# All branch gates ahead of the heads' up projection, which goes by seven block products

## The chip, the cores and the metric

One core of a Trainium2 chip. The metric is the device time of one launch in microseconds; what counts is the median of several runs. TensorE multiplies; ScalarE (ACT), VectorE (DVE) and GpSimd (POOL) prepare its operands and read its results; SyncE (SP) issues most DMAs.

## The reference

One layer of a streaming encoder over 1024 prompt tokens and 32 sample tokens, model width 1024. The part that changes is the mixer's end:

```python
z = h @ w_in                     # q | f | i | og | u | ga | gb
o = gated_norm(hgrn(q, f, i)) * silu(og)       # 8 heads of 128
y_a = o @ w_a_up                               # 1024 x 1024
y_b = (scale * groupwise(mean_w(u) - u)) @ w_b_up    # 512 x 1024
m = sigmoid(ga) * y_a + sigmoid(gb) * y_b
x = x + rmsnorm(m @ w_out, gain)
```

Before it stands a SwiGLU feed-forward layer, behind it another, then a gated per-layer embedding. Everything is float32 and must come out at nearly that precision.

## The kernel before

All tokens (T = 1056) lie in the free dimension, in G = 4 groups of N = 264 columns; features lie on the partitions. Every float32 operand is split into two float16 parts, a high and a low one, and a product is three matmuls (high x high, high x low, low x high) of 128 x 128 by 128 x 264 each.

Two kinds of product are used. `turn` (L1028) is the plain one: for each output column of 128 features and each group, all k tiles. `pair` on TensorE (L1064) computes two output columns at once by the seven block products of Strassen and Winograd: products 0 to 6, each for two halves e = 0, 1, each over 4 tiles. A chained pair adds up in PSUM: its products use banks (0,1), (2,3), (0,1), (2,3), (0,1), (0,1), (2,3); products 2, 4 and 5 go on from what is in the bank, so product 2 accumulates on product 0, and it waits until product 0 has been copied out. ACT copies products 0, 2 and 4 (`chain_copies`, L1806) and VectorE adds copies and later products (`chain_sum`, L2693, recorded as L2698).

The weights of a pair come from DRAM by SP into a ring of 16 slots. ACT scales them (`scale`, L1421, recorded as L1430). GpSimd (`pair`, L931) forms the four sums of blocks and the low parts in a fixed order: two sums, lows 0, 1, 2, a sum, lows 3, 4, the last sum, lows 5, 6 (sums L948, lows L944). ACT makes the high parts (`to_high`, L1436, recorded as L1445). The high of operand 5 is made from GpSimd's last sum, and each low follows its high. A plain unit of four weight tiles is prepared by ACT in two steps (`prep`, L1373, recorded as L1384 and L1386) and split by GpSimd (`split`, L926).

The stage "gates" has eight pairs; pair m gives column m of gA and of gB. Beside it stands "outs": in turn m the plain products of column m of both up projections (8 and 4 tiles). VectorE multiplies them by the gates and joins them into the mixed tile m, which lies in `hid`. Pair 0 has work of the last head and of the pooling around it; the pooled products "pools" (one tile each, four blocks) stand between the two products of turn 0. Then the output projection out0, out1 follows.

The order of work on each engine is written out by hand, and each engine runs its program strictly in that order. In a gate turn of ACT (`gate_turn`, L2068) it is: copies of product 0, preparation of the plain units, scaling for the next pair, copies of product 2, highs 0 and 1, copies of product 4, sigmoids of gA, high 2, sigmoid of gB (L2108), highs 3 to 6.

## Time and profile before

| | |
|---|---|
| median of 3 runs | 2333.71 us (2331.25 to 2335.29) |
| the profiled execution's own time | 2332.94 us |
| its span, first to last instruction | 2330.8 us |
| TensorE matmuls busy | 2258.5 us, 20456 instructions |
| VectorE, ACT, GpSimd busy | 1514.6, 1283.9, 1339.3 us |
| mean granted TensorE clock | 0.994 |

A time in a row is in us unless marked ns. Busy time of matmuls is pipelined, so neighbours overlap. In the rows, work, hid, ops and ring are areas of SBUF, bank is PSUM.

### The profile page before, as it was taken

What the parts mean: (1) busy time and instruction counts of PE and PEld (TensorE: products, weight loads), DVE (VectorE), ACT (ScalarE), POOL (GpSimd) and SP (SyncE); (2) the same over time, 40 slices, a digit from 0 to 9 for tenths busy, and PEclk for the clock granted to TensorE, in tenths of its full rate; (3) what the DMA queues carried; (4) which work ended last, traced back from release to release, by engine and by line L of the source; (5) the groups of instructions that cost most, each with busy time, mean ns of one, the idle gap of its engine ahead of it and who ended that gap; (6) DMA issues with size and microseconds to landing.
All of it is one profiled execution on the core that took longest, in us unless ns stands there. A gap on an engine that the chain in (4) does not pass through costs nothing.

```text
span 2330.8 us, 54611 instructions
## 1 busy us (share of the span) xinstructions
PE 2258.5 (97%) x20456; PEld 1935.7 (83%) x20456; DVE 1514.6 (65%) x2563; ACT 1283.9 (55%) x2423; POOL 1339.3 (57%) x1019
## 2 busy tenths in 40 slices
PE   8899999999998999999899999999999999999998
PEld 6788888888887888888778888877888888888786
DVE  7877767635589676667772232398687677445755
ACT  6454555433577677777563433665455455334775
POOL 2777877767614656555644543316778777677120
PEclk9999999999999999999999999999999999999999
DMA  3123222343430111111011112321232223535202
GB/s 133 50 80 103 85 88 86 129 155 115 161 107 20 41 53 45 42 48 59 24 59 41 54 63 81 112 97 37 78 105 77 86 77 93 180 123 194 70 19 75
DMA packets 155246, 195.09 MB, mean 84 GB/s; under 512 B 13168, under 2 KB 102512, under 8 KB 155120
## 3 DMA queue, kind: packets, MB, share of 16 engines
q1 hardware_dynamic: 111920, 153.59, 20.8%
q10 hardware_dynamic: 43200, 39.83, 5.2%
q8 instruction: 78, 1.28, 0.2%
q14 instruction: 48, 0.39, 0.1%
HBM read 155.49 MB, written 37.88 MB: 83 GB/s over the span
## 4 chain that ended last, share of the span: by engine, by line
PE 63%; DVE 12%; POOL 10%; ACT 6%; issue 5%; DMA 3%; SPq 1%; ACTq 0%; POOLq 0%; DVEq 0%
PE bank L1083 16%; PE bank L1086 15%; PE bank L1085 15%; POOL ring L944 5%; PE bank L1050 4%; PE bank L1052 4%; PE bank L1051 4%; DMA ring<-weights 3%; POOL ring L948 3%; DVE hid L2275 2%; DVE ops L2439 1%; DVE hid L2429 1%; DVE ops L2330 1%; DVE ops L2283 1%; POOL wtmp L948 1%
## 5 line engine op out<-in xcount | busy, mean ns | idle before, releaser
L1083 PE MATMUL bank<-ops,ring 128*128 128x264 f16 x4112 | 1139.5, 277 | 23.4 <-DVE ops L2439 8.7
L1085 PE MATMUL bank<-ops,ring 128*128 128x264 f16 x4112 | 1138.8, 277 | 0.0
L1086 PE MATMUL bank<-ops,ring 128*128 128x264 f16 x4112 | 1138.7, 277 | 0.0
L944 POOL TENSOR_TENSOR ring<-ring 128x512 f16<-128x512 f32 (+1 forms) x492 | 644.6, 1330 | 285.2 <-ACT ring L1445 285.2
L1445 ACT ACTIVATE ring<-ring 128x512 f16<-128x512 f32 (+1 forms) x492 | 286.7, 615 | 511.2 <-POOL ring L948 510.4
L1083 PEld LDWEIGHTS bank<-ops,ring 128*128 128x128 f16 x4112 | 403.6, 98 | 95.3 <-DVE ops L2439 10.3
L1086 PEld LDWEIGHTS bank<-ops,ring 128*128 128x128 f16 x4112 | 403.7, 98 | 61.7
L1085 PEld LDWEIGHTS bank<-ops,ring 128*128 128x128 f16 x4112 | 403.7, 98 | 60.4
L929 POOL TENSOR_TENSOR ring<-wtmp,ring 128x512 f16<-128x512 f32 x107 | 132.1, 1239 | 340.5 <-ACT ring L1386 339.9
L1050 PE MATMUL bank<-hid,ring 128*128 128x264 f16 x1068 | 294.9, 276 | 2.5 <-issue 1.3
L1052 PE MATMUL bank<-hid,ring 128*128 128x264 f16 x1068 | 294.8, 276 | 0.0
L1051 PE MATMUL bank<-hid,ring 128*128 128x264 f16 x1068 | 294.8, 276 | 0.0
L948 POOL TENSOR_TENSOR wtmp<-ring 128x512 f32<-128x512 f32 (+1 forms) x82 | 122.9, 1498 | 276.0 <-ACT ring L1430 275.6
L948 POOL TENSOR_TENSOR ring<-ring 128x512 f32<-128x512 f32 (+1 forms) x164 | 232.7, 1419 | 0.0
L1430 ACT ACTIVATE ring<-ring 128x512 f32<-128x512 f32 (+1 forms) x328 | 181.8, 610 | 62.7 <-DMA ring<-weights 60.6
L1050 PE MATMUL bank<-ops,ring 128*128 128x264 f16 x640 | 176.8, 276 | 9.7 <-DVE ops L2283 3.8
L1052 PE MATMUL bank<-ops,ring 128*128 128x264 f16 x640 | 176.6, 276 | 0.0
L1051 PE MATMUL bank<-ops,ring 128*128 128x264 f16 x640 | 176.6, 276 | 0.0
L1050 PEld LDWEIGHTS bank<-hid,ring 128*128 128x128 f16 x1068 | 104.5, 98 | 20.8 <-issue 1.6
L948 POOL TENSOR_TENSOR ring<-wtmp,ring 128x512 f32<-128x512 f32 (+1 forms) x82 | 114.9, 1401 | 6.4
L1051 PEld LDWEIGHTS bank<-hid,ring 128*128 128x128 f16 x1068 | 104.5, 98 | 16.9
L1810 ACT ACTIVATE work<-bank 128x264 f32<-128x264 f32 x144 | 51.3, 386 | 120.3 <-PE bank L1086 120.2
(234 smaller groups left out, 3542.4 us busy)
## 6 DMA issues: line engine op xcount, KB each, us to landing
ring<-weights SPq DMA_DIRECT2D x363, 256.0 KB, 2.8
ops<-spill SPq DMA_DIRECT2D x16, 1056.0 KB, 6.6
ring<-weights SPq DMA_DIRECT2D x120, 128.0 KB, 2.5
spill<-hid ACTq DMA_DIRECT2D x42, 264.0 KB, 3.0
spill<-hid ACTq DMA_DIRECT2D x20, 528.0 KB, 5.0
ops<-spill SPq DMA_DIRECT2D x8, 792.0 KB, 4.8
hid<-xT SPq DMA_DIRECT2D x8, 528.0 KB, 8.2
hid<-out_x ACTq DMA_DIRECT2D x8, 528.0 KB, 9.0
```

Source lines behind the costliest of these rows:

```text
L929: nc.gpsimd.tensor_tensor(low(slot), wtmp[:, u % 2, :], high(slot), ALU.subtract).then_inc(unit_ready, 1)
L944: nc.gpsimd.tensor_tensor(low(slot, kh), weight_source(name, k, kh), high(slot, kh), ALU.subtract)\
L948: nc.gpsimd.tensor_tensor(out, in0, in1, op).then_inc(wsum_ready, 1)
L1050: nc.tensor.matmul(out, whi, rhs(t, k, g, 0), start=(k == 0), stop=False)
L1051: nc.tensor.matmul(out, whi, rhs(t, k, g, 1), start=False, stop=False)
L1052: mm = nc.tensor.matmul(out, wlo, rhs(t, k, g, 0), start=False, stop=end)
L1083: nc.tensor.matmul(out, whi, xhi, start=(kk == 0 and fresh(name, k)), stop=False, skip_group_check=True)
L1085: nc.tensor.matmul(out, whi, xlo, start=False, stop=False, skip_group_check=True)
L1086: mm = nc.tensor.matmul(out, wlo, xhi, start=False, stop=end, skip_group_check=True)
L1430: nc.scalar.activation(raw(slot, kh), raw(src, kh), ACT.Copy, scale=WS).then_inc(scaled, 1)
L1445: nc.scalar.activation(high(slot, kh), weight_source(name, k, kh), ACT.Copy).then_inc(whi_ready, 1)
L1810: nc.scalar.activation(chain_copy(k, e), bank[b][:, 0:N], ACT.Copy, scale=1.0 / WS)\
```

## The change

The gates are computed first, all eight pairs one behind the other. After its sigmoid ACT stores each gate row to a DRAM tensor `gate_store` (16 rows of 128 x 1056 float32). The pooled products move between the products of gate pair 1, one block behind each of its products 0, 2, 4 and 6. During gate pairs 2 to 5 VectorE forms the block operands of the heads' outputs (`ta_add`, `ta_low`) and ACT their high parts (`ta_highs`).

The heads' up projection becomes the stage "outa", four chained pairs of two columns. Beside it stands "outb" with the plain products of the pooled branch, two columns in a turn. SP loads the four gate rows of a turn back when its pair starts (`load_gates`), and VectorE multiplies and joins. The mixed tiles now lie in `ops`, and the projection's results y in rows 8 to 15 of `hid`. The weights' stream is put in the new order. Stage "gates" has the extra landing slot of the other pair stages. The core of the diff:

```diff
     "gates": dict(pairs=KD, chained=True),
-    "outs": dict(units=3, turns=KD, ks=[KD, 4], kinds="M" * KD, banks=4, bank0=4),
+    "outa": dict(pairs=KD // 2, chained=True),
+    "outb": dict(units=2, turns=KD // 2, ks=[4, 4], kinds="M" * (KD // 2), banks=4, bank0=4),
     "out0": dict(units=6, turns=1, ks=[KD] * 3, kinds="M", banks=BANKS),
...
-BESIDE = {"outs": "gates"}
+BESIDE = {"outb": "outa"}
+MIX_UNITS = 7
...
-            return quarter(g // 2 * PRODUCTS * KH * N + g % 2 * 5 * KH * N)
+            return hidv[:, KD:2 * KD, g, :]
...
+            def load_gates(p):
+                if p == 0:
+                    b, uses = plan.product("gates", KD - 1, PRODUCTS - 1, 1)
+                    sp.wait_ge(bank_full[b], uses + 1)
+                if p >= 2:
+                    sp.wait_ge(mixed_ready, 1 + 4 * (p - 1))
+                for t in range(2):
+                    sp.wait_ge(gate_stored[t], 16 * (KD if p == 1 else 2 * p + 2))
+                for t in range(2):
+                    for n in range(2):
+                        sp.dma_start(GATE_SETS[p % 2][t][n], gate_store[4 * p + 2 * n + t])\
+                            .then_inc(gates_loaded[p % 2], 16)
...
+                if name == "outa":
+                    for p in range(s["pairs"]):
+                        load_pair(name, p, None if p else last)
+                        for u in range(units_of("outb")):
+                            load("outb", p, u,
+                                 plan.freed_by("outb", p - 1, u) if p else last.get(plan.slot("outb", u)))
+                        if p == 0:
+                            land_wait(name)
+                        load_gates(p)
...
+            def pools(t):
+                return lambda: turn("pools", 0, "M", pool_rhs, pool_ready, order=POOL_ORDER, ts=(t,))
+            def mix_rhs(t, k, g, w):
+                return hid[:, MIX0 + k, g, w * N:(w + 1) * N]
 
             pair("gates", 0, None, {(1, 1): [lambda: output_transposes(HEADS, HEADS - 1)]})
-            turn("outs", 0, "M", out_rhs, first_out_ready, ts=(0,))
-            turn("pools", 0, "M", pool_rhs, pool_ready, order=POOL_ORDER)
-            turn("outs", 0, "M", out_rhs, first_out_ready, ts=(1,))
-            with pe.Fori(1, KD) as i:
+            pair("gates", 1, None, {(0, 1): [pools(0)], (2, 1): [pools(1)], (4, 1): [pools(2)], (6, 1): [pools(3)]})
+            with pe.Fori(2, KD) as i:
                 pair("gates", i)
-                turn("outs", i, "M", out_rhs)
+            pe.wait_ge(head_ready, HEADS)
+            pe.wait_ge(ta_ready, 4 * KH)
+            pe.wait_ge(mixed_ready, 1)
+            with pe.Fori(0, KD // 2) as i:
+                pair("outa", i, rhs=ta_rhs)
+                turn("outb", i, "M", mix_rhs)
...
+            def gate_turn(m):
+                freed = product_before("gates", m)
+                last = m == KD - 1
+                high0 = first_highs("outa") if last else None
+                dst_a, dst_b = ([w[:, 0:T] for w in TMP_FIRST] if m < 2 else [gate_row(0), gate_row(1)])
+                def ahead(*ks):
+                    if last:
+                        high0(*ks)
+                    else:
+                        to_high("gates", m + 1, ks, freed)
+                def scale_next():
+                    if last:
+                        scale("outa", 0)
+                    else:
+                        scale("gates", m + 1)
+                chain_copies("gates", m, 0)
+                if m == 0:
+                    first_highs("gates")(5, 6)
+                    chain_copies("gates", m, 2)
+                    pooled_high(1)
+                    chain_copies("gates", m, 4)
+                    pooled_high(2)
+                    onorm_high(HEADS - 1, W[3])
+                    scale_next()
+                    ahead(0, 1)
+                else:
+                    if m == 1:
+                        mixed_high(0)
+                    if 3 <= m < 3 + KH:
+                        ta_highs(m - 3, 4)
+                    scale_next()
+                    chain_copies("gates", m, 2)
+                    if m == 1:
+                        mixed_high(1)
+                    ahead(0, 1)
+                    chain_copies("gates", m, 4)
+                    if m == 1:
+                        mixed_high(2)
+                    for t in range(2):
+                        act.wait_ge(gate_stored[t], 16 * m)
+                for e in range(2):
+                    b = chained("gates", m, 5, e)
+                    nc.scalar.activation(dst_a[:, (2 * e + 1) * N:(2 * e + 2) * N], bank[b][:, 0:N],
+                                         ACT.Sigmoid, scale=1.0 / WS).then_inc(bank_read[b], 1)
+                sums_read("gates", m, 1)
+                nc.scalar.activation(dst_a.rearrange("p (e s n) -> p e s n", e=2, s=2)[:, :, 0, :],
+                                     ga_even.rearrange("p (e n) -> p e n", e=2), ACT.Sigmoid).then_inc(gate_ready, 1)
+                ahead(2)
+                if 2 <= m < 2 + KH:
+                    ta_highs(m - 2, 1, 2, 3)
+                for e in range(2):
+                    act.wait_ge(bank_read[plan.product("gates", m, 5, e)[0]], plan.product("gates", m, 5, e)[1] + 1)
+                act.wait_ge(gate_ready, 2 * m + 1)
+                act.dma_start(gate_store[2 * m], dst_a).then_inc(gate_stored[0], 16)
+                if m == 0:
+                    pooled_high(3)
+                sums_read("gates", m, 3, 6)
+                nc.scalar.activation(dst_b, gb_all, ACT.Sigmoid).then_inc(gate_ready, 1)
+                ahead(3)
+                if m == 1:
+                    mixed_high(3)
+                ahead(4)
+                act.wait_ge(gate_ready, 2 * m + 2)
+                act.dma_start(gate_store[2 * m + 1], dst_b).then_inc(gate_stored[1], 16)
+                ahead(5, 6)
+            def out_turn(i):
+                freed = product_before("outa", i)
+                last = i == KD // 2 - 1
+                def ahead(*ks):
+                    if not last:
+                        to_high("outa", i + 1, ks, freed)
+                chain_copies("outa", i, 0)
+                prep("outb", i, 0, 1)
+                if last:
+                    prep("out0", 0, 0, 1, 2)
+                else:
+                    scale("outa", i + 1)
+                chain_copies("outa", i, 2)
+                ahead(0, 1)
+                chain_copies("outa", i, 4)
+                ahead(2, 3, 4, 5, 6)
+                if last:
+                    prep("out0", 0, 3, 4, 5)
+                for m in (2 * i, 2 * i + 1):
+                    for e in range(2):
+                        act.wait_ge(mix_summed, 2 * m + e + 1)
+                        nc.scalar.activation(mix_tile(m, e, 0), mix_f32(m, e), ACT.Copy).then_inc(mix_high, 1)
...
-                def gate_turn(m, dst_a, dst_b, last=False):
...
-                    else:
-                        prep("outs", m, 0, 1, 2)
-                        if not last:
-                            scale("gates", m + 1)
-                        chain_copies("gates", m, 2)
-                        ahead(0, 1)
-                        chain_copies("gates", m, 4)
-                        act.wait_ge(mixed_ready, m * G + 1)
...
-                    sums_read("gates", m, 3, 6)
-                    nc.scalar.activation(dst_b, gb_all, ACT.Sigmoid).then_inc(gate_ready, 1)
-                    if first:
-                        for t in range(4):
-                            mixed_high(t)
-                    ahead(3, 4, 5, 6)
-                    if last:
-                        prep("out0", 0, 0, 1, 2, 3, 4, 5)
...
+            def ta_add(kk, n):
+                b12, b22, b21 = head_parts(kk, 0, 1), head_parts(kk, 1, 1), head_parts(kk, 1, 0)
+                first = {1: b12, 2: b22, 3: b22, 4: b21}[n]
+                minus = {1: head_parts(kk, 0, 0), 3: b12}.get(n)
+                t = ta_f32(n)
+                step(V_.tensor_tensor(t, first[0], minus[0] if minus else ta_f32({2: 1, 4: 2}[n]), ALU.subtract))
+                if minus:
+                    step(V_.tensor_tensor(t, t, minus[1], ALU.subtract))
+                V_.tensor_tensor(t, t, first[1], ALU.add).then_inc(ta_summed, 1)
+                dve.wait_ge(ta_summed, 4 * kk + n)
+            def ta_low(kk, n):
+                dve.wait_ge(ta_high, 4 * kk + n)
+                V_.tensor_tensor(ta_split(n, kk, 1), ta_f32(n), ta_split(n, kk, 0), ALU.subtract).then_inc(ta_ready, 1)
 
             def gates():
-                sums_a("gates", 0, lambda g: ga_even[:, g // 2 * N:(g // 2 + 1) * N])
-                pooled_low(1)
-                pooling(2, 2 * HEADS - 1, 1, 5)
-                onorm(HEADS - 1, W[3])
-                sums_b_odd("gates", 0, lambda g: gcols(gb_all, g))
-                pooled_low(2)
-                onorm_low(HEADS - 1, W[3])
-                pooling(3, 2 * HEADS - 1, 3, 6)
-                sums_b_even("gates", 0, lambda g: gcols(gb_all, g))
-                pooled_low(3)
-                first_gated(0, lambda g: gcols(TMP_FIRST[0], g))
-                for t in range(3):
-                    mixed_low(t)
-                mixed(3)
-                joins(0, lambda g: gcols(TMP_FIRST[0], g), lambda g: gcols(TMP_FIRST[1], g),
-                      lambda g: hid[:, M0, g, :])
-                with dve.Fori(1, KD) as m:
-                    chain.enter(m, 1, 2 * G)
-                    gate_sums(m)
-                    first_gated(m, lambda g: hidv[:, TMP0, g, :])
-                    joins(m, lambda g: hidv[:, TMP0, g, :], lambda g: hidv[:, TMP0 + 1, g, :],
-                          lambda g: hid[:, bass.ds(m + M0, 1), g, :].rearrange("p a n -> p (a n)"))
-                chain.leave(KD - 1)
-            def gate_sums(m):
-                sums_a("gates", m, lambda g: ga_even[:, g // 2 * N:(g // 2 + 1) * N])
-                sums_b_odd("gates", m, lambda g: gcols(gb_all, g))
-                sums_b_even("gates", m, lambda g: gcols(gb_all, g))
-            def first_gated(m, a):
-                for g in range(G):
-                    gated(m, 0, g, a(g))
-            def joins(m, a, s, dst):
-                there = []
-                for g in range(G):
-                    there.append(gated(m, 1, g, s(g)))
-                    if g == 1:
-                        there[0]()
-                        join(a(0), s(0), dst(0))
-                for g in range(1, G):
-                    there[g]()
-                    join(a(g), s(g), dst(g))
+                def first_steps():
+                    pooled_low(1)
+                    pooling(2, 2 * HEADS - 1, 1, 5)
+                    onorm(HEADS - 1, W[3])
+                def second_steps():
+                    pooled_low(2)
+                    onorm_low(HEADS - 1, W[3])
+                    pooling(3, 2 * HEADS - 1, 3, 6)
+                sums_of(0, first_steps, second_steps, lambda: pooled_low(3))
+                mixed_low(0)
+                sums_of(1, lambda: mixed_low(1), lambda: mixed_low(2), lambda: mixed(3))
+                dve.wait_ge(state_stored, 32 * HEADS)
+                dve.wait_ge(head_ready, HEADS)
+                for m in range(2, KD):
+                    kk = m - 2
+                    def blocks():
+                        if 1 <= kk <= KH:
+                            ta_low(kk - 1, 4)
+                        if kk < KH:
+                            for n in (1, 2, 3):
+                                ta_add(kk, n)
+                    def lows():
+                        if kk < KH:
+                            for n in (1, 2, 3):
+                                ta_low(kk, n)
+                            ta_add(kk, 4)
+                    sums_of(m, blocks, lambda: None, lows)
+                for i in range(KD // 2):
+                    outs(i)
+            def mix_add(m, e):
+                other = GATE_SETS[m // 2 % 2][1][m % 2][:, 2 * e * N:(2 * e + 2) * N].rearrange("p (s n) -> p s n", s=2)
+                V_.tensor_tensor(mix_f32(m, e), mix_f32(m, e), other, ALU.add).then_inc(mix_summed, 1)
...
+            def outs(i):
+                (ga0, ga1), gbs = GATE_SETS[i % 2]
+                parity = ga0.rearrange("p (e s n) -> p e s n", e=2, s=2)
+                if i == 0:
+                    dve.wait_ge(gate_ready, 2 * KD)
+                sums_a("outa", i, lambda g: ga_even[:, g // 2 * N:(g // 2 + 1) * N])
+                dve.wait_ge(gates_loaded[i % 2], 64 * (i // 2 + 1))
+                own_sums("outa", i, 1)
+                step(V_.tensor_tensor(parity[:, :, 0, :], parity[:, :, 0, :],
+                                      ga_even.rearrange("p (e n) -> p e n", e=2), ALU.mult))
+                sums_b_odd("outa", i, lambda g: gcols(gb_all, g))
+                for e in range(2):
+                    b, uses = plan.product("outa", i, 5, e)
+                    dve.wait_ge(bank_full[b], uses + 1)
+                    V_.scalar_tensor_tensor(out=parity[:, e, 1, :], in0=bank[b][:, 0:N], scalar=1.0 / WS,
+                                            in1=parity[:, e, 1, :], op0=ALU.mult, op1=ALU.mult).then_inc(bank_read[b], 1)
+                sums_b_even("outa", i, lambda g: gcols(gb_all, g))
+                own_sums("outa", i, 3, 6, 5)
+                step(V_.tensor_tensor(ga1, ga1, gb_all, ALU.mult))
+                for t in range(2):
+                    for g in range(G):
+                        b, uses = plan.job("outb", i, G * t + g)
+                        dve.wait_ge(bank_full[b], uses + 1)
+                        V_.scalar_tensor_tensor(out=gcols(gbs[t], g), in0=bank[b][:, 0:N], scalar=1.0 / WS,
+                                                in1=gcols(gbs[t], g), op0=ALU.mult, op1=ALU.mult).then_inc(bank_read[b], 1)
+                        if g % 2:
+                            for g2 in (g - 1, g):
+                                b, uses = plan.job("outb", i, G * t + g2)
+                                dve.wait_ge(bank_read[b], uses + 1)
+                            mix_add(2 * i + t, g // 2)
+                        if t and g == 1:
+                            mix_low(2 * i, 0)
+                            mix_low(2 * i, 1)
+                for e in range(2):
+                    mix_low(2 * i + 1, e)
```

`chain_copies`, `prep`, `scale`, `to_high`, `pair` and GpSimd's program are unchanged. `first_highs(name)(k)` is `to_high` for a stage's first pair.

## Rows read from the trace of the kernel before

**Rows 1.** Page: busy time, share of the span, instructions.

```profile
span 2330.8 us, 54611 instructions
PE 2258.5 (97%) x20456; PEld 1935.7 (83%) x20456; DVE 1514.6 (65%) x2563; ACT 1283.9 (55%) x2423; POOL 1339.3 (57%) x1019
```

**Rows 2.** Windows: a pair, its plain products, turns 1 to 7; start:end, length, busy.

```profile
1211.47:1230.37 18.90, 18.90 (x170) 16.44 (x168) 6.38 (x17) 10.62 (x22) 10.37 (x9) 1.00 0.23 71
1230.37:1246.57 16.20, 16.20 (x146) 14.09 (x144) 4.44 (x11) 3.27 (x5) 7.19 (x7) 1.00 0.10 33
1211.47:1457.17 245.70, 245.70 (x2186) 213.70 (x2184) 72.37 (x184) 98.67 (x190) 110.45 (x94) 1.00 0.20 62
```

**Rows 3.** Waits of TensorE, 1163.6 to 1457.2: us, times, longest.

```profile
PE bank L1050 <- issue: 1.3, 1, 1.3
PE bank L1083 <- DVE work L2698: 1.1, 1, 1.1
PE bank L1050 <- DVE hid L3025: 1.0, 1, 1.0
```

**Rows 4.** Timeline of ACT in turn 1: start, length, instruction, idle before.

```profile
1220.49 0.65 ACT L1810 ACTIVATE work<-bank 128x264 f32<-128x264 f32 x2
...
1231.17 1.08 ACT L2108 ACTIVATE hid<-work 128x1056 f32<-128x1056 f32 x1 [1.86 <-DVE work L2698]
1232.16 0.61 ACT L1445 ACTIVATE ring<-ring 128x512 f16<-128x512 f32 x1
...
1236.38 1.15 ACT L1445 ACTIVATE ring<-ring 128x512 f16<-128x512 f32 x2 [3.09 <-POOL ring L948]
```

**Rows 5.** Timeline of GpSimd around the end of gate pair 1.

```profile
1229.39 1.16 POOL L944 TENSOR_TENSOR ring<-ring 128x512 f16<-128x512 f32 x1 [3.71 <-ACT ring L1445]
...
1232.85 1.16 POOL L944 TENSOR_TENSOR ring<-ring 128x512 f16<-128x512 f32 x1 [1.07 <-ACT ring L1445]
1233.96 1.16 POOL L944 TENSOR_TENSOR ring<-wtmp,ring 128x512 f16<-128x512 f32 x1
1235.07 1.27 POOL L948 TENSOR_TENSOR ring<-ring 128x512 f32<-128x512 f32 x1
1237.09 2.28 POOL L944 TENSOR_TENSOR ring<-ring 128x512 f16<-128x512 f32 x2 [0.74 <-ACT ring L1445]
```

**Rows 6.** Timeline of VectorE there: its last sum of the pair.

```profile
1230.64 0.43 DVE L2698 SCALAR_TENSOR_TENSOR work<-bank,work 128x264 f32<-128x264 f32 x1 [0.99 <-PE bank L1086]
```

**Rows 7.** Timeline of ACT in turn 0.

```profile
1174.57 0.62 ACT L1384 ACTIVATE wtmp<-ring 128x512 f32<-128x512 f32 x1
...
1184.19 2.17 ACT L1430 ACTIVATE ring<-ring 128x512 f32<-128x512 f32 x4
...
1196.41 1.07 ACT L2108 ACTIVATE hid<-work 128x1056 f32<-128x1056 f32 x1
```

**Rows 8.** Timeline of GpSimd in turn 0: lows 0 to 2 of pair 1.

```profile
1190.80 4.35 POOL L944 TENSOR_TENSOR ring<-ring 128x512 f16<-128x512 f32 x3
```

**Rows 9.** One line of VectorE, two SBUF inputs, 528 elements: ns min/median/max.

```profile
L2492 DVE SCALAR_TENSOR_TENSOR u<-work x40: 694/1078/1771, 97.0 to 1966.2; 128x528 f32<-128x528 f32 x40
L2492 DVE SCALAR_TENSOR_TENSOR work<-work x40: 694/1018/1770, 115.9 to 1984.7; 128x528 f32<-128x528 f32 x40
```

**Rows 10.** One line of GpSimd, the lows: ns min/median/max.

```profile
L944 POOL TENSOR_TENSOR ring<-ring x492: 908/1162/2370, 58.0 to 2134.0; 128x512 f16<-128x512 f32 x152, 128x384 f16<-128x384 f32 x12
```

**Rows 11.** Page: DMA issues, KB each, median us from issue to landing.

```profile
ring<-weights SPq DMA_DIRECT2D x363, 256.0 KB, 2.8
...
spill<-hid ACTq DMA_DIRECT2D x20, 528.0 KB, 5.0
```

**Rows 12.** Window with full DMA queues; the last number is GB/s.

```profile
620.00:628.00 8.00, 7.87 (x71) 6.61 (x69) 0.00 (x0) 6.71 (x13) 7.04 (x7) 1.00 1.09 361
```

**Rows 13.** Windows around two waits of TensorE; granted clock third from the end.

```profile
1111.00:1115.00 4.00, 0.86 (x6) 0.56 (x5) 4.00 (x3) 0.84 (x2) 3.04 (x2) 0.98 0.00 0
1115.00:1122.00 7.00, 6.03 (x29) 4.46 (x30) 3.09 (x6) 4.06 (x7) 0.00 (x0) 0.53 0.00 0
...
1547.00:1550.00 3.00, 0.38 (x4) 0.11 (x2) 2.93 (x4) 2.76 (x6) 1.93 (x2) 1.00 0.06 19
```

138 lines of the change are left out of this document (73 added, 65 removed).

## The prediction

> **What bounds the kernel now.** TensorE does. The page gives it 2258.5 us of 2330.8 [rows 1]. The windows over the changed stage sharpen this: from the second gate pair to the start of the output projection, 245.70 us, TensorE has no idle time at all, and a turn is 18.90 us of block products and 16.20 us of plain products [rows 2]. A block pair has 7 products x 2 halves x 4 tiles x 3 passes = 168 matmuls, so one costs 0.1125 us; the 144 plain ones agree. The waits of TensorE in the stage are three small ones in the first turn, 1.3 + 1.1 + 1.0 us [rows 3]. Fewer matmuls are therefore worth their full price, but only while nothing else is late. So the next question is what ACT, GpSimd and VectorE do around the end of a gate pair, which the plain products now cover: the timeline of each there [rows 4 to 6].
>
> **Removed from TensorE.** The heads' up projection was 8 columns x 8 tiles x 4 groups x 3 passes = 768 matmuls; as four block pairs it is 4 x 168 = 672. 96 x 0.1125 = -10.8 us. The three waits go too if their causes do: -3.4 us. The pooled products move, they do not shrink.
>
> **What the plain products covered.** In each gate turn ACT's program ends with the sigmoid of gB, the highs of operands 3 and 4 of the next pair, then those of 5 and 6; the next turn begins with the copies of product 0. The high of operand 5 needs GpSimd's last sum, which stands behind the lows of 3 and 4. Before, 16.2 us of plain products ran meanwhile. Now the next pair starts at once, and its product 2 accumulates in the banks of product 0, which must have been copied: with products 0 and 1 at 2.7 us each, by 5.4 us after the pair's start. The same instructions in the turn that ends at 1230.37: VectorE's last sum starts 0.27 after the end [rows 6]; the sigmoid of gB runs 1231.17 to 1232.25, high 3 starts 1232.16 [rows 4]; low 3 1232.85, low 4, then the sum, until 1236.34 [rows 5]; highs 5 and 6 end at 1237.53 [rows 4], 7.16 us after the end. A copy (0.39; two take 0.65 [rows 4]) then ends at 7.5. TensorE waits 7.5 - 5.4 = 2.1 us. ACT's two DMA issues of 528 KB (a kind that lands in 5.0 [rows 11]; an issue is short beside that) fit in its 3.09 us wait for the sum [rows 4]; cover gone, the issue alone would delay the copies. This arises behind gate pairs 2 to 7 (the last before the first pair of the heads' projection): 6 x 2.1 = +12.6 us. Nothing of the change shortens the chain.
>
> **Behind pair 1** the last pooled block gives TensorE 12 x 0.1125 = 1.35 us, but its four ACT evictions (some 0.4 us each, by the 0.39 of a copy) stand between highs 3 and 4: copies end at 7.5 + 1.2 = 8.7 against 5.4 + 1.35. +1.9 us.
>
> **Behind pair 0** both sides are late. Before, the scaling of pair 1's weights ran 1184.19 to 1186.36 on ACT [rows 7], and GpSimd had the three first lows only from 1190.80, interleaved with VectorE's pooling [rows 8]; plain products hid it. The six preparation steps of the plain weights that stood among these (some 0.62 each [rows 7]) are gone: the first two delayed the pooled high by 1.2 us, and one lock wait less on VectorE gives about 1 more, so I move the chain 2.2 us earlier (1.1 to 3.8 possible, the latter all six). Pair 0 ends at 1186.2 - 1.1 = 1185.1. The first low is then ready near 1190.8 + 1.2 - 2.2 = 1189.8, a wait of 4.7. The sigmoid of gB ended at 1197.48 [rows 7], now 1195.3; plus the chain above, 1237.53 - 1232.25 = 5.3, and a copy, 0.3: 1200.9. TensorE wants it at 1185.1 + 5.4 + 1.35 = 1191.85. Both waits together +9.1 us (7.4 to 10.2).
>
> **The block operands.** In gate pairs 2 to 5 VectorE forms them: ten adds and four lows of 528 elements, all with two SBUF inputs. The nearest row takes 0.694 us at its shortest and 1.018 to 1.078 at the median [rows 9]; GpSimd's subtract likewise has 1.162 at the median and 2.370 at the most [rows 10]. They hold each other up. Behind the pair's end five such operations meet low 3, low 4 and the sum: between 0 and 3 x 0.69 = 2.1 us later. I take 1.2, four times: +4.8 (0 to 8.3). Inside the pair, eight adds at 0.8 with their own waits, 6.4 us, stand ahead of VectorE's reading of product 3, and five GpSimd operations (6.0 us by their kinds [rows 5, 10]) fall among them. From the sums of product 1 (8.4 us) to where product 6 wants that bank (18.3 less a read of 0.43) there are 9.5 us, needed are 6.4 to 12.4: 0 to 2.9, I take 1.5: +6.0 (0 to 11.6). The Trainium skill's page "SBUF — State Buffer" (Who interferes with whom) says that GpSimd and a VectorE operation with two SBUF inputs hold a shared port exclusively for a whole instruction; by that rule every meeting costs a whole operation, and the sum would be up to 3.5 + 5.6 = 9 us higher. The medians above the shortest ones agree with it in kind.
>
> **The gates' way through DRAM.** Stores: 16 x 528 KB on ACT's queue, waited for a turn later, hidden. Loads: four of 528 KB on SP's queue per projection turn, issued when the pair starts, and the next pair's four weight units queue behind them on SP; one plain unit goes ahead. 0.26 + 2.16 + 1.05 = 3.47 MB; with a full queue the trace moves 361 GB/s [rows 12], 9.6 us, and the first and last latency (2.8 for one unit alone [rows 11]) bring the last unit to about 11.3. ACT scales these units ahead of the copies of product 2, wanted at 10.8 by product 4: the last scale 0.6, a copy 0.4: 12.2, +1.4 in turns 1 and 2. In turn 3 it is three preparations of the output projection's units, 1.25 each: about 13.2, +2.4. In turn 0 the plain units' preparation must first wait for GpSimd's seventh low, 1239.37 - 1230.37 = 9.0 [rows 5], then takes 2.5, the scaling 2.2, a copy 0.4: 14.1 against 10.8 + 2.1: +1.2. Sum +6.4. If the loads were done sooner than ACT gets there, nearly 0; with 20% less bandwidth 12. The first operation of VectorE on a loaded gate has until product 6, and waits for nothing. The pooled units' and the output stage's new tiles cost nothing: same counts, the matmuls hide them.
>
> **Sum.** -10.8 - 3.4 + 9.1 + 1.9 + 12.6 + 4.8 + 6.0 + 6.4 = +26.6. The profiled execution took 2332.94 (span 2330.8 and 2.1 around it); the median is 2333.71, so 2360.
>
> **Rivals.**
> Only the chain on ACT (0.20): the locks and the loads cost nothing. -14.2 + 7.4 to 9.1 + 1.9 + 12.6 = +8 to +9: 2342. For it: locks cost only where both engines are ready at once, and GpSimd idles in such a turn, 3.71 us before low 2 alone [rows 5]. Against it: VectorE has fourteen such operations in a turn.
> Faster (0.06): the copies of product 0 come in time, because GpSimd and ACT run the same chain sooner when nothing plain stands between. It decides at 5.4 us: highs 5 and 6 would have to end 2.1 us sooner than 7.16. Then only the first turn is left, at perhaps half: -14.2 + 4 = -10, 2324. Nothing in rows 4 to 6 has the slack.
> No change (0.05): the chain is shortened by half of that and the first turn costs 7.4: -14.2 + 7.4 + 1 + 6 = 0, 2334.
> The clock falls (0.17): from 1111 TensorE is busy 0.86 of 4.00 us, and over the next 7.00 us the granted clock is 0.53, that is 1.2 in place of 2.4 GHz [rows 13], 7 x 0.47 = 3.3 us lost. If it comes behind four or five pairs, whose waits I put at 3.3: +14 to 17 more, 2375. Against it: from 1547 TensorE is busy 0.38 of 3.00 us, and the clock stays full [rows 13]. In the first turn the slow stretch would fall into the second wait. The Trainium skill's page "TensorE: Matmul & The Clock Gate" (HAM oscillation — how this bites in real kernels) warns of waits that return in each turn of a loop, as these would; by it the time would be this rival's.
> The forecast holds 0.52.
>
> **Range and chances.** Below: only the chain with its least first turn, +8. Above: all upper ends, -14.2 + 10.2 + 1.9 + 12.6 + 8.3 + 11.6 + 12 = +42, 2376, and the clock's rival. 2340 to 2378. A measurement of this kernel tells 0.2%, 4.7 us, from no change. Faster 0.06, same 0.05, slower 0.89.
>
> **What would show it.** TensorE's waits before the third product of gate pairs 1 to 7 and of the first projection pair, released by ACT's bank copies, 2 to 3.5 us each; two waits near the start of gate pair 1, the first released by GpSimd's low; waits before product 6 in pairs 2 to 5, released by VectorE; before product 4 of each projection pair, behind ACT's scaling that itself waits for DMA. 96 matmuls fewer in TensorE's count. It is wrong if the copies of product 0 run before highs 5 and 6 or if those end within 5 us of the pair's end.

## The result, and the profile after

The changed kernel takes 2372.43 us (median of 4 runs, 2364.39 to 2378.57) against 2332.57 for the kernel before in the same comparison: ratio 1.0167, 95% interval 1.0135 to 1.0200. That is 39.9 us slower, where 26.6 were forecast: inside the stated range, and nearer to the rival with the clock (2375, chance 0.17) than to the forecast's own 2360.

The page of the changed kernel, the lines that answer to [rows 1] and [rows 11]:

```profile
span 2370.1 us, 54307 instructions
PE 2264.4 (96%) x20360; PEld 1933.7 (82%) x20360; DVE 1570.8 (66%) x2563; ACT 1315.2 (55%) x2491; POOL 1384.8 (58%) x1047
...
gate_store<-hid ACTq DMA_DIRECT2D x16, 528.0 KB, 3.1
...
ops<-gate_store SPq DMA_DIRECT2D x12, 528.0 KB, 5.7
```

TensorE has its 96 matmuls fewer and is yet busy 5.9 us longer. So there are two losses: time in which it stands, and time in which it works slowly. Windows of the trace split them. The first window is the changed stage, from gate pair 0 to the first product of the output projection; the others lie around what follows a wait. The third number from the end is the granted clock.

```profile
1168.25:1497.76 329.51, 293.06 (x2458) 245.96 (x2458) 169.25 (x252) 159.09 (x320) 179.66 (x138) 0.95 0.30 106
1192.00:1200.00 8.00, 5.93 (x38) 4.58 (x39) 7.20 (x8) 3.46 (x6) 6.34 (x5) 0.79 0.20 73
1202.00:1210.00 8.00, 5.54 (x36) 3.97 (x35) 2.37 (x6) 5.95 (x15) 4.66 (x5) 0.79 0.35 103
1275.00:1285.00 10.00, 7.45 (x41) 5.40 (x42) 7.24 (x8) 6.13 (x13) 7.23 (x6) 0.66 0.19 65
1302.00:1309.00 7.00, 5.93 (x38) 4.58 (x39) 5.76 (x7) 5.46 (x13) 5.12 (x4) 0.76 0.24 75
1326.00:1333.00 7.00, 5.62 (x36) 4.30 (x37) 1.92 (x3) 5.46 (x13) 4.81 (x5) 0.76 0.56 187
1370.00:1378.00 8.00, 6.59 (x44) 5.15 (x45) 1.48 (x3) 5.37 (x11) 5.15 (x4) 0.79 0.90 350
1473.00:1483.00 10.00, 6.74 (x38) 4.93 (x39) 0.86 (x2) 4.88 (x11) 3.46 (x3) 0.66 0.37 131
```

The same stage in the kernel before:

```profile
1163.66:1457.17 293.51, 289.02 (x2554) 248.29 (x2554) 113.20 (x246) 128.62 (x253) 132.78 (x110) 1.00 0.19 59
```

The stage grew by 329.51 - 293.51 = 36.0 us. Idle time of TensorE went from 4.49 to 36.45, +31.96. Its busy time should have fallen by 10.8 to 278.2, and is 293.06: 14.8 us more. The seven short windows give the same from the other side: a clock of 0.79 over 8 us is 0.21 x 8 = 1.7 us lost, and 1.7 + 1.7 + 3.4 + 1.7 + 1.7 + 1.7 + 3.4 = 15.3. In these stretches TensorE runs partly at 1.2 in place of 2.4 GHz; in the trace they are seven stretches of 3.3 to 5.9 us in which a matmul starts every 0.22 us and not every 0.11. Sum: 31.96 - 10.8 + 14.8 = 36.0.

Who was waited for in the stage (the chain copies by ACT are L1882, the chain sums by VectorE L2820, the lows by GpSimd L1013):

```profile
PE bank L1152 <- ACT work L1882: 29.6, 12, 3.7
PE bank L1152 <- POOL ring L1013: 4.5, 1, 4.5
PE bank L1152 <- DVE work L2820: 1.5, 2, 1.0
PE bank L1314 <- ACT work L1908: 0.9, 1, 0.9
```

These sixteen waits stand where the kernel before had four: the three of [rows 3], and one that [rows 3] leaves out and that both kernels have alike, before the transposes of the last head:

```profile
PE bank L1245 <- ACT work L1836: 0.9, 1, 0.9
```

The timeline of TensorE gives each of the sixteen its place. Those before product 2 of pairs 3 to 6, and the last one, before product 4 of projection turn 3:

```profile
1254.22 0.28 PE L1152 MATMUL bank<-ops,ring 128*128 128x264 f16 x1 [3.10 <-ACT work L1882]
...
1277.55 0.40 PE L1152 MATMUL bank<-ops,ring 128*128 128x264 f16 x1 [3.07 <-ACT work L1882]
...
1303.07 0.28 PE L1152 MATMUL bank<-ops,ring 128*128 128x264 f16 x1 [3.57 <-ACT work L1882]
...
1327.38 0.28 PE L1152 MATMUL bank<-ops,ring 128*128 128x264 f16 x1 [3.57 <-ACT work L1882]
...
1476.26 0.40 PE L1152 MATMUL bank<-hid,ring 128*128 128x264 f16 x1 [3.75 <-ACT work L1882]
```

The chain behind a pair's end, ACT in pair 3 (compare [rows 4]), and GpSimd beside it:

```profile
1269.73 1.08 ACT L2205 ACTIVATE hid<-work 128x1056 f32<-128x1056 f32 x1 [1.47 <-DVE work L2820]
1270.72 0.61 ACT L1517 ACTIVATE ring<-ring 128x512 f16<-128x512 f32 x1
...
1276.00 1.15 ACT L1517 ACTIVATE ring<-ring 128x512 f16<-128x512 f32 x2 [4.14 <-POOL ring L1017]
1277.05 0.65 ACT L1882 ACTIVATE work<-bank 128x264 f32<-128x264 f32 x2
```

```profile
1271.42 1.69 POOL L1013 TENSOR_TENSOR ring<-ring 128x512 f16<-128x512 f32 x1 [2.28 <-ACT ring L1517]
1273.07 1.62 POOL L1013 TENSOR_TENSOR ring<-wtmp,ring 128x512 f16<-128x512 f32 x1
1274.65 1.26 POOL L1017 TENSOR_TENSOR ring<-ring 128x512 f32<-128x512 f32 x1
```

It is link by link the chain of [rows 4, 5]: sigmoid of gB, highs 3 and 4, lows 3 and 4, last sum, highs 5 and 6, copy. The two lows take 1.69 and 1.62 in place of 1.16. The first copy ends at about 1277.4 and TensorE resumes at 1277.55.

### The profile page after: what moved, and what is told of

The parts are those of the page before. It is cut to its first block, busy times and chain, and to the rows that moved or that the text cites. A ratio compares the mean times of both kernels' runs of the same rounds, so it can differ in the third digit from the quotient of the medians.

```text
span 2370.1 us, 54307 instructions
## 1 busy us (share of the span) xinstructions
PE 2264.4 (96%) x20360; PEld 1933.7 (82%) x20360; DVE 1570.8 (66%) x2563; ACT 1315.2 (55%) x2491; POOL 1384.8 (58%) x1047
## 4 chain that ended last, share of the span: by engine, by line
PE 63%; DVE 12%; POOL 8%; issue 7%; ACT 6%; DMA 3%; SPq 1%; ACTq 0%; POOLq 0%; DVEq 0%
PE bank L1152 17%; PE bank L1154 17%; PE bank L1155 17%; POOL ring L1013 4%; DMA ring<-weights 3%; PE bank L1119 3%; PE bank L1121 3%; PE bank L1120 3%; POOL ring L1017 3%; DVE hid L2397 2%; DVE ops L2561 1%; DVE hid L2551 1%; DVE ops L2405 1%; ACT ring L1502 1%; POOL wtmp L1017 1%
## 5 line engine op out<-in xcount | busy, mean ns | idle before, releaser
L1152 PE MATMUL bank<-ops,ring 128*128 128x264 f16 x4112 | 1144.5, 278 | 48.1 <-ACT work L1882 21.9
L1154 PE MATMUL bank<-ops,ring 128*128 128x264 f16 x4112 | 1143.8, 278 | 0.0
L1155 PE MATMUL bank<-ops,ring 128*128 128x264 f16 x4112 | 1143.4, 278 | 0.0
L1013 POOL TENSOR_TENSOR ring<-ring 128x512 f16<-128x512 f32 (+1 forms) x516 | 680.0, 1337 | 304.5 <-ACT ring L1517 304.5
L1517 ACT ACTIVATE ring<-ring 128x512 f16<-128x512 f32 (+1 forms) x516 | 300.9, 616 | 540.4 <-POOL ring L1017 538.7
L1017 POOL TENSOR_TENSOR wtmp<-ring 128x512 f32<-128x512 f32 (+1 forms) x86 | 128.3, 1492 | 299.7 <-ACT ring L1502 299.3
L998 POOL TENSOR_TENSOR ring<-wtmp,ring 128x512 f16<-128x512 f32 x91 | 112.7, 1241 | 288.8 <-ACT ring L1458 288.2
L1119 PE MATMUL bank<-ops,ring 128*128 128x264 f16 x896 | 248.2, 277 | 10.7 <-DVE ops L2405 4.8
L1120 PE MATMUL bank<-ops,ring 128*128 128x264 f16 x896 | 248.1, 277 | 0.0
L1121 PE MATMUL bank<-ops,ring 128*128 128x264 f16 x896 | 248.1, 277 | 0.0
L1017 POOL TENSOR_TENSOR ring<-ring 128x512 f32<-128x512 f32 (+1 forms) x172 | 246.1, 1431 | 0.0
L1502 ACT ACTIVATE ring<-ring 128x512 f32<-128x512 f32 (+1 forms) x344 | 192.2, 613 | 71.0 <-DMA ring<-weights 68.9
L1152 PE MATMUL bank<-hid,ring 128*128 128x264 f16 x620 | 173.1, 279 | 11.6 <-ACT work L1882 10.1
L1154 PE MATMUL bank<-hid,ring 128*128 128x264 f16 x620 | 173.1, 279 | 0.0
L1155 PE MATMUL bank<-hid,ring 128*128 128x264 f16 x620 | 173.0, 279 | 0.0
L1119 PE MATMUL bank<-hid,ring 128*128 128x264 f16 x556 | 153.5, 276 | 0.1
L1120 PE MATMUL bank<-hid,ring 128*128 128x264 f16 x556 | 153.5, 276 | 0.0
L1121 PE MATMUL bank<-hid,ring 128*128 128x264 f16 x556 | 153.5, 276 | 0.0
L1017 POOL TENSOR_TENSOR ring<-wtmp,ring 128x512 f32<-128x512 f32 (+1 forms) x86 | 121.4, 1411 | 6.7
```

The costliest lines, as they stand in the source:

```text
L998: nc.gpsimd.tensor_tensor(low(slot), wtmp[:, u % 2, :], high(slot), ALU.subtract).then_inc(unit_ready, 1)
L1013: nc.gpsimd.tensor_tensor(low(slot, kh), weight_source(name, k, kh), high(slot, kh), ALU.subtract)\
L1017: nc.gpsimd.tensor_tensor(out, in0, in1, op).then_inc(wsum_ready, 1)
L1119: nc.tensor.matmul(out, whi, rhs(t, k, g, 0), start=(k == 0), stop=False)
L1120: nc.tensor.matmul(out, whi, rhs(t, k, g, 1), start=False, stop=False)
L1121: mm = nc.tensor.matmul(out, wlo, rhs(t, k, g, 0), start=False, stop=end)
```

## The experiments

All are edits of the changed kernel. The table has the ratio to the kernel before with its interval, and of the profiled execution the stage, TensorE's busy and idle time in it, and "excess": the busy time beyond what its matmuls cost at full clock. That cost is the 289.0 us of the kernel before less 10.8, or 278.2, with 10.8 or 16.2 more for 96 or 144 added matmuls. A difference of two ratios is worth 2333 us times that difference.

| kernel | ratio | stage | busy | idle | excess |
|---|---|---|---|---|---|
| before | 1 | 293.5 | 289.0 | 4.5 | 0 |
| changed | 1.0167 (1.0135 to 1.0200) | 329.5 | 293.1 | 36.4 | 14.8 |
| e1_copies_first | 1.0150 (1.0122 to 1.0178) | 325.7 | 293.2 | 32.4 | 15.0 |
| e2_no_block_operands | 1.0134 (1.0096 to 1.0171) | 322.7 | 290.4 | 32.3 | 12.1 |
| e3_loads_early | 1.0122 (1.0093 to 1.0150) | 323.5 | 291.4 | 32.1 | 13.2 |
| e5_filler_matmuls | 1.0169 (1.0132 to 1.0206) | 321.9 | 295.2 | 26.7 | 6.2 |
| e6_adds_split | 1.0085 (1.0064 to 1.0105) | 312.0 | 286.7 | 25.3 | 8.5 |
| e7_out_turn_order | 1.0123 (1.0105 to 1.0142) | 321.4 | 289.5 | 31.9 | 11.3 |
| e8_all_orders | 1.0008 (0.9998 to 1.0017) | 296.7 | 280.8 | 15.9 | 2.5 |
| e9_all_and_loads | 1.0009 (0.9998 to 1.0019) | 298.0 | 280.7 | 17.3 | 2.5 |
| e10_last_waits | 0.9978 (0.9968 to 0.9987) | 287.4 | 279.7 | 7.8 | 1.4 |
| e11_changed_again | 1.0174 (1.0159 to 1.0189) | 329.9 | 293.0 | 36.9 | 14.8 |
| e12_filler_16 | 1.0145 (1.0126 to 1.0165) | 325.8 | 296.8 | 29.0 | 7.8 |
| e13_filler_24 | 1.0150 (1.0134 to 1.0165) | 326.1 | 302.1 | 24.0 | 7.7 |

### The chain on ACT

```diff
                 act.dma_start(gate_store[2 * m + 1], dst_b).then_inc(gate_stored[1], 16)
+                if last:
+                    chain_copies("outa", 0, 0)
+                else:
+                    chain_copies("gates", m + 1, 0)
                 ahead(5, 6)
```

The copies of product 0 leave the head of the next turn, except in the first.

> ACT copies product 0 of the next pair ahead of highs 5 and 6, in gate turns 0 to 7. If the order on ACT is the cause, TensorE's waits before product 2 (1.8, 3.3, 3.2, 3.7, 3.7, 2.2, 2.3 us, and the second one in pair 1, 2.6) go, 20 to 23 us, and with them the stretches at half clock between pairs 2 and 7, another 5 to 9: 2341 us. If the block operands' locks on VectorE and GpSimd set the pace, the wait only moves, to product 6 or to GpSimd's lows: some 10 us less, 2362. If nothing but the clock costs, 2360.

Measured 2368.05 us: neither 2341 nor 2362, and not told from the changed kernel (the intervals of the ratios overlap). All waits before product 2 of the gate pairs and of the first projection pair are gone, 17.5 us behind pairs 2 to 7 and 4.1 behind pairs 0 and 1, and yet the idle time fell by only 4.0. Of the 21.6 us, 12.1 came back before product 6, 2.5 before product 4 of the pairs, and 3.7 before product 4 of projection turn 0 (4.60 for 0.89). VectorE and TensorE in pair 4 of this kernel:

```profile
1273.01 1.66 DVE L3166 TENSOR_TENSOR u<-hid 128x528 f32<-128x528 f16 x1
1274.70 0.71 DVE L3168 TENSOR_TENSOR u<-u,hid 128x528 f32<-128x528 f32 x1
1275.45 1.66 DVE L3169 TENSOR_TENSOR u<-u,hid 128x528 f32<-128x528 f32 x1
...
1284.31 0.77 DVE L2825 SCALAR_TENSOR_TENSOR work<-bank,work 128x264 f32<-128x264 f32 x2
```

```profile
1284.87 0.40 PE L1152 MATMUL bank<-ops,ring 128*128 128x264 f16 x1 [4.06 <-DVE work L2825]
```

The eight adds run from 1273.01 to 1284.27, 11.3 us, and only then VectorE reads the banks that product 6 wants: a wait of 4.06, where the changed kernel has at most 1.01. The two waits of a pair cover each other: the time that TensorE stood before product 2 was time that VectorE had for its adds. The wait was released by what the forecast said, ACT's copies behind highs 5 and 6, but its removal alone is worth next to nothing. The work behind the copies was late as well.

### Without the block operands

Left out: the adds, lows and highs of the block operands; the projection's products read the heads' split outputs in their place.

> The adds, lows and highs of the block operands are left out (TensorE reads split head outputs in their place, the same number of matmuls; the product is not the reference's). If they delay GpSimd and VectorE by the forecast's two terms, the waits behind pairs 2 to 5 fall from 3.3 to 3.7 to the 2.1 of pairs 6 and 7 (-5.6 us), those before product 6 (0.6 and 1.2) go, and with shorter waits a part of the half clock (-3 to -8): 2360 us. If the order on ACT alone makes the waits, nothing moves: 2372.

Measured 2366.69 us, where 2360 was expected. The waits before product 6 are gone, and those before product 2 of pairs 3 to 6 fall to 2.07 to 2.35, like the 2.1 behind pairs 6 and 7 which never met an add. In pair 4:

```profile
1269.39 0.28 PE L1149 MATMUL bank<-ops,ring 128*128 128x264 f16 x1 [2.08 <-ACT work L1878]
```

So the bare chain costs the 2.1 us of the forecast, and the adds beside GpSimd's lows lengthen it by 1.0 to 1.5. The waits behind the loads grew by 1.9 meanwhile, from 8.0 to 9.9.

### The gates' loads

```diff
+                        if p:
+                            load_gates(p)
                         for u in range(units_of("outb")):
...
                         if p == 0:
                             land_wait(name)
-                        load_gates(p)
+                            load_gates(p)
```

> SP issues the next turn's four gate loads one turn earlier, behind that turn's weights and ahead of its plain units. If the weights' landing behind 2.2 MB of gates is what ACT waits for, the waits before product 4 of projection turns 1 to 3 (2.2, 1.5, 3.9 us) go and the slow stretch behind the last one too (3.4): -11 us, 2361. The 1.05 of turn 0 stays. If the length of ACT's own program is the cause, nothing changes: 2372.

Measured 2364.01 us, where 2361 was expected. The waits behind the loads in turns 1 to 3 fell from 7.1 us to 0.3; turn 0 gave 2.7 of it back. The rival cure leaves the loads alone and puts ACT's copies of products 2 and 4 of the projection turns ahead of its scaling, and in turn 3 ahead of preparing the output projection's units; the pooled units are still prepared before the copies of product 4:

```diff
                 chain_copies("outa", i, 0)
+                if i == 0:
+                    chain_copies("outa", i, 2)
                 prep("outb", i, 0, 1)
+                if i:
+                    chain_copies("outa", i, 2)
+                chain_copies("outa", i, 4)
                 if last:
                     prep("out0", 0, 0, 1, 2)
                 else:
                     scale("outa", i + 1)
-                chain_copies("outa", i, 2)
                 ahead(0, 1)
-                chain_copies("outa", i, 4)
```

> The changed kernel with one edit in its four projection turns: ScalarE makes its copies of the chain of products 2 and 4 ahead of its scaling of finished tiles and its preparation of the next block, instead of behind them. The loads of the branch gates stay where they are. Theory A of the prediction (the waits before product 4, 2.2, 1.5 and 3.9 us in turns 1 to 3, are the gate loads landing late): the gates reach ScalarE at the same time, but its copies no longer stand behind the work that needs them, so the waits go from 8.6 us to under 2, and with them about 3 us of half clock: some 2362 us (2356 to 2367). Theory B (the pooled operands themselves are late, however ScalarE is ordered): waits stay within 1 us of what they are, 2370 to 2374. e3_loads_early (2364) took the loads forward instead; if both gain the same 8 us, the two are one cause seen from two sides.

Measured 2362.38 us, as theory A said. In this second cure no wait before product 4 is left, and three of 1.3 before product 2 are new. Both cures leave 6.0 us of waits in the projection turns, where the changed kernel has 10.1. The transfers were late, but what TensorE felt was only that the copies stood behind them in ACT's program.

### The clock

```diff
+            half = cst[:, :].bitcast(F16)
+
+            def filler():
+                pe.wait_ge(mixed_ready, 1)
+                for _ in range(16):
+                    nc.tensor.matmul(bank[4][:, 0:N], half[:, 0:P], half[:, P:P + N], start=True, stop=True)
+
             with pe.Fori(2, KD) as i:
-                pair("gates", i)
+                pair("gates", i, None, {(1, 1): [filler]})
```

> 16 matmuls on constants into an unused bank (1.8 us) run in the wait ahead of product 2 of gate pairs 2 to 7; nothing reads them. The waits themselves stay as they are, filled. If the surplus over the forecast is lost to the half clock, the stretches at half clock between 1276 and 1331 us (3 of them, 13.6 us, 6.8 lost) go or shrink: 5 to 7 us less, 2366. If the clock's fall is hidden in the waits, 2372; if the filler is not hidden, up to 11 us more, 2383.

Measured 2370.60 us, where 2366 was expected, but with an interval too wide to tell. So it was run again beside the changed kernel, and with 24 matmuls:

> The changed kernel once more, without an edit, in the same comparison as the two kernels that fill its waits: the earlier filler run had a clear profile (busy time of TensorE 8 to 9 us under the changed kernel's, after its own 96 matmuls are taken off) and times too scattered to say. Every theory: ratio 1.0167 as before (1.015 to 1.018).

> The same kernel as e5_filler_matmuls: 16 matmuls on constants in the wait before product 2 of gate pairs 2 to 7; no wait is shorter than before, only filled by 1.8 us. Theory A (in the changed kernel the granted clock falls behind these waits, and this costs some 15 us over the stage, 9 of them behind the waits filled here): 6 to 9 us under e11_changed_again, no half clock in the turns of pairs 2 to 6. Theory B (the clock shown in one profile is chance, and the time is set by the waits alone): within 3 us of e11_changed_again.

> 24 matmuls (2.7 us) in each of the same six places. In pairs 3 to 6 they fill 3.1 to 3.6 us of wait nearly whole; behind pairs 1 and 6 they overrun waits of 1.6 and 2.1 by 1.1 and 0.6 us, so up to 1.7 us more work stands in the way of the stage's end. Theory A: same clock as e12_filler_16, time 0 to 3 us above it and still 4 us or more under e11_changed_again. Theory B: 2 us above e11_changed_again.

Measured 2374.00, 2369.50 and 2369.52 us. The changed kernel from the wait in pair 3 to the projection's start:

```profile
1250.00:1368.00 118.00, 101.59 (x841) 84.68 (x840) 59.90 (x74) 58.05 (x118) 73.56 (x56) 0.94 0.27 93
```

and nearly the same stretch with 16 matmuls in each wait:

```profile
1250.00:1366.00 116.00, 106.70 (x937) 90.71 (x934) 56.44 (x74) 58.74 (x120) 74.33 (x57) 1.00 0.33 115
```

With the waits filled the clock stays at 1.00. In all three filler profiles the excess is 6.2 to 7.8 us in place of 14.8, as theory A said. Of these 7 to 9 us the medians show 4.5 (theory A had 6 to 9 for 16 matmuls, theory B at most 3), and the ratios 6.8 and 5.6 (0.0029 and 0.0024 of 2333; the intervals overlap). So the clock's share is likely real in the time, and smaller there than in the excess.

The profiles show why. Against e11_changed_again the excess fell by 7.0 and 7.1 us, but idle time and filler together grew by 2.9 and 3.3, and the stage became only 4.0 and 3.7 us shorter. With the clock full TensorE comes sooner to what it waits for. In e12_filler_16 a wait of 1.01 us stands before product 6 of pairs 3, 4 and 5:

```profile
1283.37 0.28 PE L1152 MATMUL bank<-ops,ring 128*128 128x264 f16 x1 [1.01 <-DVE work L2827]
```

The unfilled kernel has it only in pair 3 of its first profile, where the clock stayed full, and in e11 in none of the three; and before product 4 of projection turn 0, e12 waits 2.39 us where e11 waits 0.88. Half clock and waits cover each other as two waits do. From the output projection on, where nothing differs, the three filler profiles took 878 to 880 us and all others 872 to 877; this is not explained.

### Orders that leave no wait

First e1 together with VectorE's third add behind the odd sums, and the copies of product 2 ahead of the scaling:

```diff
+                    chain_copies("gates", m, 2)
                     scale_next()
-                    chain_copies("gates", m, 2)
...
-                            for n in (1, 2, 3):
+                            for n in (1, 2):
                                 ta_add(kk, n)
+
+                    def third():
+                        if kk < KH:
+                            ta_add(kk, 3)
...
-                    sums_of(m, blocks, lambda: None, lows)
+                    sums_of(m, blocks, third, lows)
```

> On top of e1_copies_first: in the turns of gate pairs 2 to 7 VectorE's third adds of the block operands (ta_add 3) go behind its odd branch sums instead of ahead of them, and ScalarE's copies of product 2 go ahead of its next scaling. Nothing is left out. Theory A (the waits before product 6, 4.2 us in each of pairs 3 to 5 of e1, are the chain sums held back by VectorE's adds, which run at less than half speed beside GpSimd): waits before products 4 and 6 of pairs 2 to 5 go from 16.7 us in sum to under 4, and the three 6.8 us stretches of half clock that stand behind them go too, worth about another 8 to 10: about 2348 us (2342 to 2356), 16 to 24 under e1_copies_first's 2368. Theory B (the shared access, not the order, is the cause: the adds merely move on and hold back the next thing): the waits show up before product 0 or 2 of the next pair at the same size, 2362 to 2370.

Measured 2358.14 us, 10 below e1, where 16 to 24 were expected. The waits in pairs 2 to 6 went down to 7.3 us, not under 4; the stretches of half clock behind them are gone. A long wait, 4.60 in e1, grew in projection turn 0:

```profile
PE bank L1152 <- ACT work L1882: 14.4, 7, 5.6
PE bank L1152 <- DVE work L2825: 4.9, 3, 1.7
```

The 5.6 is that of turn 0, which e7's order is made for. Then all together: e6, e7, and in the first turn ACT's scaling, copies and highs ahead of its later pooled highs (e8); and the same with the early loads (e9).

> All reorderings together: e6_adds_split, the projection turns of e7_out_turn_order, and in the first pair's turn ScalarE scales and makes its copies before it prepares the later high parts. Same work, same 20,360 matmuls, only other orders on ScalarE and VectorE. Theory A (the 96 matmuls less are a real gain of 10.8 us, and all that was lost are waits and the half clock behind them): with waits down from 39 us to about 8 and half clock from 31 us to about 10, the stage comes to some 290 us against 293.5 before, so about 2330 us (2322 to 2338): same as before or a little faster. Theory B (some other work that the change adds, such as the stores of the gates and the reloads, costs TensorE by itself): at least 2345.

> e8_all_orders, and the branch gates are read back from DRAM a projection turn earlier, as in e3_loads_early. Theory A (once ScalarE's copies no longer stand behind the gates' reader, the time of the loads is free): within 2 us of e8_all_orders. Theory B (the loads' lateness still shows in the pooled operands of the next turn): 3 to 6 us faster than e8_all_orders. If the stage is below 293.5 us, this kernel is faster than the kernel before, by up to 10 us.

Measured 2336.55 and 2336.03 us: theory A in both, though e8's stage is 296.7 us with 15.9 of idle time, where some 290 and about 8 were expected. With the copies in order the time of the loads is free. What was left in e8:

```profile
PE bank L1152 <- DVE work L2828: 7.9, 4, 3.0
PE bank L1152 <- ACT work L1882: 6.3, 6, 1.3
PE bank L1314 <- ACT work L1908: 1.1, 1, 1.1
PE bank L1119 <- DVE hid L3137: 0.7, 1, 0.7
```

The last kernel takes those: `ta_low(kk - 1, 4)` goes between the first and the second add, the first turn's even sums go ahead of `pooling(3, ...)`, and the copies of the next turn's product 0 go ahead of the last high of the mixed operands.

> On top of e8_all_orders, three orders more: VectorE's fourth low part of a block goes behind its first add instead of ahead of it (its idle 2.1 us in pairs 3 to 5, in which it waited for ScalarE, should fill); in the first pair the last even sums go ahead of the last pooling (the 3.1 us wait of pair 1); in the projection turns ScalarE's copies of the next turn's product 0 go ahead of its last high part of the mixed operands (three waits of 1.45 us). No work is left out. Theory A (each remaining wait is the one engine that the chain of waits names, and nothing is late behind it): waits of the stage from 17.9 us to 4 to 8 us, the stage from 296.7 to some 285, and the time 2325 us (2321 to 2331), faster than the kernel before by 0.2 to 0.6%. Theory B (the engines beside TensorE are full in these turns, so that a wait taken away comes back one product further on, as it did in e1_copies_first): the waits' sum stays over 13 us, and the time within 3 us of e8_all_orders.

Measured 2329.47 us (11 runs, 2324.54 to 2332.71), ratio 0.9978 (0.9968 to 0.9987). That is 5.1 us faster than the kernel before by the ratio (the medians of this comparison, 2329.47 and 2333.53, are 4.1 apart), and by the ratios 44 less than the changed kernel, with the same work in another order. Its waits and its stage:

```profile
PE bank L1152 <- ACT work L1882: 6.4, 4, 4.0
PE bank L1314 <- ACT work L1908: 0.9, 1, 0.9
PE bank L1119 <- DVE hid L3137: 0.4, 1, 0.4
```

```profile
1163.42:1450.83 287.41, 279.65 (x2459) 240.21 (x2459) 178.28 (x252) 156.78 (x320) 189.06 (x138) 0.99 0.35 121
```

The waits' sum is 7.8 us, at the upper end of the expected 4 to 8, and so is the time in its range. The stage is 6.1 us shorter than before. The wait of pair 1, 2.96 in e8, did not go: as one of 3.98 it stands a little further on, before product 2.

## Why the prediction was right, and what it under-sized

Right: the sign, the range and the mechanism, that is, the places of the waits and what released each; only those before product 6 came in pairs 2 and 3 alone. That the time fell inside the range owes something to luck: a term of 14.8 us was left out of the sum, and others erred the other way. By its own terms, in us (measured: the profile of the changed kernel):

| term | forecast | measured |
|---|---|---|
| 96 matmuls less | -10.8 | -10.8 by count and price; e10's busy time fell by 9.4, with 1.4 of excess |
| the first turn's old waits | -3.4 | 0.92 - 4.49 = -3.6, all idle time but the wait that both have |
| behind pair 0 | +9.1 | 4.46 + 2.46 = +6.9 |
| behind pair 1 | +1.9 | +1.6 |
| the chain behind pairs 2 to 7, with the locks on it | 12.6 + 4.8 = +17.4 | 3.10 + 3.07 + 3.57 + 3.57 + 2.08 + 2.14 = +17.5 |
| before product 6 | +6.0 | 0.45 + 1.01 = +1.5 |
| the gates' loads | 1.2 + 1.4 + 1.4 + 2.4 = +6.4 | 0.89 + 2.04 + 1.31 + 3.75 = +8.0 |
| granted clock | 0 in the sum (a rival) | +14.8 |
| sum | +26.6 | +36.0 in the stage |

**The chain.** Worked out from five rows of the plain-covered end of a pair, it came out within 0.1 us over six pairs. The bare chain is the part that was read off (12.6; in e2, which has nothing else, the six waits sum to 12.8). The 4.8 for the locks was a choice out of 0 to 8.3, so the tenths are luck. The turn of the trace in which work is hidden shows already how long it takes when the cover is gone.

**The clock** is the term that failed. It had a chance of 0.17 as a rival of 2375, with "+14 to 17 more", and 14.8 came. Part of this match is luck. The rival had it all behind four or five pairs, and by the windows 8.5 us lie there, 3.4 in the first turn and 3.4 in projection turn 3. The forecast held against it that TensorE was busy 0.38 of 3.00 us once with the clock full [rows 13]. One such stretch proved little. In the changed kernel the clock also stayed full behind the 3.10 wait of pair 3, and fell at the 3.07 of the next. It fell behind seven of sixteen waits: the 4.46, the 2.46, the 3.07, both of 3.57, the 2.14 and the 3.75. In the second profile of the same kernel (e11) it fell behind eight, others among them: behind the 3.12 of pair 3 and a 1.97 in projection turn 2, and not behind the 2.56 of the first turn. The excess was 14.8 again. In e10 it fell once, behind the 4.0. The Trainium skill's page "TensorE: Matmul & The Clock Gate" (HAM oscillation — how this bites in real kernels) warns of waits that come again in each turn of a loop; the trace agrees, with 0.94 over 118 us and 1.00 where they are filled. A term for it should have stood in the sum, at less than 14.8: the fillers took 7.0 us of the excess away and gained 4.0 in the stage, and part of a half clock hides waits.

**Product 6** was mis-sized in the room and not in the price. The eight adds were put at 6.4 to 12.4 us, at about 11 for the sum; they take 9.5 in pair 3 and 11.3 in e1 (0.71 an add alone, 1.55 to 1.66 beside GpSimd, in the rows below). But the prediction gave VectorE 9.5 us for them and forgot that the wait before product 2, which it had just forecast, gives it 3 more. Waits in one turn were added up that cover each other; e1 shows the other half of the bill, 4.06 before product 6 when the first is gone. Half clock covers it too: in e12, with the clock full, the waits before product 6 are 0.50 + 3 x 1.01 = 3.5 and not 1.5.

**Behind pair 0** the second wait was 2.46 where 4.4 was meant. Behind the first wait TensorE lost 1.7 us to the clock (the window of 1192 to 1200) and so came to the second later: part of this wait is booked as clock. The first was 4.46 for 4.7.

**The loads** were late by the amounts forecast in turns 0 and 2, and by 0.6 and 1.3 more in turns 1 and 3. In turn 3 the first preparation waits for its weights until 1471.94. That the order on ACT cures it, with the transfers left as they are, was not foreseen.

**Around the stage** the profiled execution lost 4.6 us before it, where the kernels do not differ, and gained 1.3 behind it. The start of the stage lies between 1159.26 and 1168.25 in the profiles of the kernels here, so nothing of this is put down to the change. The timed 39.9 against 36.0 has an interval of 31 to 47.

## What to carry to other kernels

When work that covers another engine's chain is moved away, read the chain's length in the old trace and set it against the matmuls that are left; then go through the turn with the new waits in place, since one wait gives the others time, and take them all away together, or the gain does not show (e1: 4 us of 21.6; e10: all but 7.8). Put the copies that free a bank ahead of everything on their engine that waits for DMA or for another engine. And price a wait that comes back in each turn at more than its length: here 32 us of new waits went with 15 us of busy time at half clock. What a cure of the clock alone gives back is less, 4 of 7 us here.
